# Reordered split of operands into high and low parts at the start, the second norm and the end of a two-block transformer kernel

## What was changed

There are four parts.

- The first norm: all four blocks of normed rows have buffers of their own; VectorE takes one more of the eight row groups of the fourth modulation product, ScalarE makes its square root once ahead, and the column work, the splits and the split of the first weights stand in another order on both engines. A DMA of bias windows waits for the first weights and no longer for x.
- The second norm: a bank now holds one block of columns of all four row blocks, ScalarE takes the odd column blocks and VectorE the even ones, the products of the first up weights start on the first pair of column blocks, the first weights' high and low parts are made ahead of the norm, and the idle products are gone.
- The expert stage: VectorE makes the low parts of the last activations ahead of those of weight parts 2 and 3. Within the loop the order of VectorE's work stays the same; the loop's boundary moves by two weight parts.
- The end: the high parts of gate halves 0 to 2 are made ahead of ScalarE's last rows and their low parts ahead of the adds, the add of block 2 goes ahead of gate half 3, TensorE's add of the last block goes behind the first transposes, and the last block's rows are stored in two halves.

A few more units of the embedding product move by one place, and one low part ahead of an output weight's is made before it.

```diff
     posi = at(R + 35 * KB, [P, 2, NT], I32, name="posi")
     posf = at(R + 35 * KB + 64, [P, 2, NT], name="posf")
     junk = at(R + 66 * KB, [P, D], name="junk")
-    xn = [at(R + 70 * KB, [P, D], name="xn0"), at(R + 74 * KB, [P, D], name="xn1")]
-
-    xn_mlp = [at(R + 8 * KB, [P, D], name="xn_mlp0"), at(R + 12 * KB, [P, D], name="xn_mlp1")]
+    xn = [at(R + o * KB, [P, D], name=f"xn{i}") for i, o in enumerate((70, 74, 48, 52))]
+
+    xn_mlp = [at(R + o * KB, [P, D], name=f"xn_mlp{i}") for i, o in enumerate((8, 12, 0, 4))]
...
                        else 44 + 2 * (k - 19)) * KB, [P, S], FR, name=f"act_top{k}") for k in range(FB)]
     u_hi = [at(o, [P, KT, 2 * P], FR, name=f"up_hi{i}") for i, o in enumerate((48 * KB, 80 * KB))]
     u_lo = [at(o, [P, KT, 2 * P], FR, name=f"up_lo{i}") for i, o in enumerate((56 * KB, 88 * KB))]
+
+    u_lo_first = at(R + 32 * KB, [P, KT, 2 * P], FR, name="up_lo_first")
...
 
 
-    WARM = {"win": 4, "mT": 12, ("step", 1, 2): 4, "o1": 3, "wout": 6,
-            ("norm", 1, 0): 10, ("norm", 1, 3): 7, "up": 14, ("step", 2, 3): 11, ("step", 2, 4): 8,
+    WARM = {"win": 7, "mT": 12, ("step", 1, 2): 4, "o1": 3, "wout": 6,
+            ("step", 2, 3): 11, ("step", 2, 4): 8,
...
     for n in range(2):
         for t in range(NT):
             product(("wout", n, t))
-    norm_order(1)
-    kept_warm("up")
+    for k in range(KT):
...
             half_done(sp, nb - 1, 11)
             sp.dma_start(pp[:, :, :], pp_d.rearrange("(t p) n -> p t n", p=P)).then_inc(s_ppb, 16)
-            for t in range(NT):
+            for t in range(NT - 1):
                 sp.wait_ge(s_out, t + 1)
                 sp.dma_start(out[0, t * P:(t + 1) * P, :], xo[t % 2][:, :]).then_inc(s_stored[t % 2], 16)
-            for parity in range(2):
-                sp.wait_ge(s_stored[parity], 16 * NT // 2)
+            for n in range(2):
+                cs = slice(n * CW, (n + 1) * CW)
+                sp.wait_ge(s_out, NT + n)
+                sp.dma_start(out[0, (NT - 1) * P:, cs], xo[1][:, cs]).then_inc(s_stored[1], 16)
+            sp.wait_ge(s_stored[0], 32)
...
             link(nc.gpsimd.tensor_copy(relrow[:, nrel:], relrow[:, nrel - 1:nrel].broadcast_to([H, 3 * P - nrel])))
             pool.dma_start(ext_d[:, :], relrow[:, :]).then_inc(s_ext, 16)
             pool.wait_ge(s_ext, 32)
-            for t in range(NT):
-                pool.wait_ge(s_x[t], 16)
+            slot, value = arrives[("win", 0)]
+            pool.wait_ge(ring_in[slot], value)
             window = bass.AP(tensor=ext_d.tensor, offset=ext_d.offset + 1, ap=[[1, P], [3 * P, H], [1, 2 * P]])
             pool.dma_start(biasr[:, :, :], window).then_inc(s_biasr, 16)
...
             b = full(act_e, ("cT",))
             take(fn(cvec[:, :], b[:, 0:8], ACT.Silu), ("cT",))
             copy_out(modrow[0][:, :], ("ada", 0))
+            fn(stat[:, 20:21], eps[:, 0:1], ACT.Sqrt)
             b = full(act_e, ("vecs",))
             fn(vec[:, 8:NV], b[:, 8:NV], ACT.Copy)
             fn(vec[:, VEC1:VEC1 + CWA], b[:, VEC1:VEC1 + CWA], ACT.Copy)
             take(fn(vec[:, VEC2:VEC2 + 2 * FB + 48], b[:, VEC2:VEC2 + 2 * FB + 48], ACT.Copy), ("vecs",))
-            norm(0, squared=lambda: copy_out(modrow[1][:, :], ("ada", 3)), then=lambda t: top(("win", 0), 0) if t == 1 else None)
+            def square0(t):
+
+                act_e.wait_ge(s_x[t], 16)
+                link(fn(junk[:, :], x[:, t, :], ACT.Square, accum_out=stat[:, t:t + 1]))
+                fn(stat[:, 20 + t:21 + t], stat[:, t:t + 1], ACT.Sqrt, scale=1.0 / D, bias=eps[:, 0:1]).then_inc(s_sq, 1)
+
+            def columns0(t):
+
+                label = ("xT", 0, t, 0)
+                b = full(act_e, label)
+                for k in range(4):
+                    a, sh = norm_cols(0, k)
+                    ins = fn(hT[:, k, t * P:(t + 1) * P], b[:, k * P:(k + 1) * P], ACT.Identity, scale=a, bias=sh)
+                take(ins, label)
+
+            square0(0)
+            square0(1)
+            square0(2)
+            copy_out(modrow[1][:, :], ("ada", 3))
+            square0(3)
+            act_e.wait_ge(s_mod, 1)
+            columns0(0)
+            hT_hi(0, 0)
+            top(("win", 0), 0)
+            for t in range(1, NT):
+                columns0(t)
+                hT_hi(0, t)
             top(("win", 0), 1)
             full(act_e, ("xT", 0, NT - 1, 1))
             top(("win", 1), 0)
...
                 if c:
                     full(act_e, ("up", c - 1, 1, gv))
                 elif gv == 0:
-                    full(act_e, ("wout", 1, NT - 1))
+                    half_left(act_e, ("wout", 1), 0)
                 else:
                     act_e.wait_ge(s_tlo, 2 * NT)
                 fn(u_hi[gv][:, :, :], up_half(c, gv), ACT.Copy).then_inc(s_uhi, 1)
 
-            norm(1, then=lambda t: up_hi(0, 0) if t == 2 else None)
+            up_hi(0, 0)
+            for t in range(NT):
+                act_e.wait_ge(s_xr, NT + t + 1)
+                k = NT + t
+                link(fn(junk[:, :], x[:, t, :], ACT.Square, accum_out=stat[:, k:k + 1]))
+                fn(stat[:, 20 + k:21 + k], stat[:, k:k + 1], ACT.Sqrt, scale=1.0 / D, bias=eps[:, 0:1]).then_inc(s_sq, 1)
+            for p in range(KT // 2):
+                k = 2 * p + 1
+                label = ("xT", 1, k)
+                b = full(act_e, label)
+                a, sh = norm_cols(1, k)
+                fn(hTs[0][:, k, :], b[:, :], ACT.Identity, scale=a, bias=sh)
+                take(fn(hT[:, k, :], b[:, :], ACT.Identity, scale=a, bias=sh), label)
+                taken(act_e, ("xT", 1, k - 1))
+                fn(hTs[0][:, k - 1, :], hT[:, k - 1, :], ACT.Copy).then_inc(s_thi, 1)
             up_hi(0, 1)
 
             def act_hi(k):
...
                     take(fn(fgate[t % 2][:, n * CW:(n + 1) * CW], b[:, :], ACT.Sigmoid), label)
 
-            last_rows(0)
             gate_top(0)
             gate_top(1)
+            gate_top(2)
+            last_rows(0)
             last_rows(1)
-            gate_top(2)
             square(0)
             square(1)
             columns(0)
...
             slot = arrived(("ada", 3))
             wv = part(slot, 0, KT, CW)
             b = acquire(("ada", 3))
-            for k in range(KT // 2):
+            for k in range(KT // 2 - 1):
                 mm(b[:, :], srep[:, k, :], wv[:, k, :], start=k == 0, stop=False)
...
                 taken(pe, ("oT", 1, t))
             for n in range(2):
                 project(("wout", n), lambda t: ("wout", n, t), of(hT_top[1]), of(hT_low))
-            norm(1)
-            keep_warm("up")
-
-            b = acquire(("up", 0, 0, 0))
+            for t in range(NT):
+                pe.wait_ge(s_xn, NT + t + 1)
+                for k in range(KT):
+                    label = ("xT", 1, k)
+                    b = bank[bank_of[label][0]] if t else acquire(label)
+                    ins = tr(b[:, t * P:(t + 1) * P], xn_mlp[t][:, k * P:(k + 1) * P])
+                    if t == NT - 1:
+                        publish(ins, label)
+
+            first_up = [None, None]
+
+            def first_up_hi(p):
+
+                for b2 in range(2):
+                    if p == 0:
+                        first_up[b2] = acquire(("up", 0, b2, 0))
+                    for k in (2 * p, 2 * p + 1):
+                        mm(first_up[b2][:, :], u_hi[0][:, k, b2 * P:(b2 + 1) * P], hTs[0][:, k, :], start=k == 0, stop=False)
+
+            def first_up_lo(p):
+
+                pe.wait_ge(s_tlo, NT + p + 1)
+                for b2 in range(2):
+                    for k in (2 * p, 2 * p + 1):
+                        mm(first_up[b2][:, :], u_hi[0][:, k, b2 * P:(b2 + 1) * P], hTs[1][:, k, :], start=False, stop=False)
+
             pe.wait_ge(s_uhi, 1)
-            pe.wait_ge(s_thi, 2 * NT)
-            for k in range(KT):
-                mm(b[:, :], u_hi[0][:, k, 0:P], hTs[0][:, k, :], start=k == 0, stop=False)
-            pe.wait_ge(s_tlo, 2 * NT)
-            for k in range(KT):
-                mm(b[:, :], u_hi[0][:, k, 0:P], hTs[1][:, k, :], start=False, stop=False)
+            for p in range(KT // 2):
+                pe.wait_ge(s_thi, NT + p + 1)
+                first_up_hi(p)
+                if p:
+                    first_up_lo(p - 1)
+            first_up_lo(KT // 2 - 1)
             pe.wait_ge(s_ulo, 1)
-            for k in range(KT):
-                ins = mm(b[:, :], u_lo[0][:, k, 0:P], hTs[0][:, k, :], start=False, stop=k == KT - 1)
-            publish(ins, ("up", 0, 0, 0))
+            for b2 in range(2):
+                for k in range(KT):
+                    ins = mm(first_up[b2][:, :], u_lo_first[:, k, b2 * P:(b2 + 1) * P], hTs[0][:, k, :], start=False, stop=k == KT - 1)
+                publish(ins, ("up", 0, b2, 0))
             for c in range(FB // 2):
-                for gv in range(2):
+                for gv in range(0 if c else 1, 2):
                     pe.wait_ge(s_ulo, 2 * c + gv + 1)
...
```

(117 more changed lines are left out.)

## What the kernel has to compute

```python
# first block
mod = silu(c) @ w_ada + b_ada
sh_a, sc_a, g_a, sh_m, sc_m, g_m = split(mod, 6)
h = modulate(rmsnorm(x, g_attn_norm), sh_a, sc_a)
proj = h @ w_in
...
x = x + g_a * (concat(o_mla, o_ca) @ w_out)
h = modulate(rmsnorm(x, g_mlp_norm), sh_m, sc_m)
u = causal_dwconv(h @ w_up, conv_w, conv_b)
gate, val = split(u, 2)
x = x + g_m * ((silu(gate) * val) @ w_down)
# second block
...
x = x + moe(rmsnorm(x, g_ffn_norm))      # 4 of 32 experts for each row
gate = sigmoid(rmsnorm(x, g_ple_norm) @ w_ple_gate)
x = x + (p @ w_ple_proj) * gate
```

## The kernel as it stood

| | |
|---|---|
| median of 3 runs | 2267.93 us (2262.88 to 2270.87) |
| the profiled execution | 2266.95 us, span 2265.1 us |
| TensorE matmul busy | 2189.1 us (97%) |
| VectorE busy | 1808.4 us (80%) |
| ScalarE busy | 1452.5 us (64%) |
| GpSimd busy | 460.0 us (20%) |
| DMA | 560.41 MB, mean 247 GB/s |
| granted TensorE clock, mean | 0.989 |

### Profiler output for the unedited kernel

How to read it: one execution, slowest core, us unless ns; L and a number is a source line. 1 busy time by engine, 2 the same in 40 slices (tenths; PEclk the granted TensorE clock), 3 DMA queues, 4 the chain that set the end, 5 groups by cost and what they waited for, 6 DMA issues and landing times.

```text
span 2265.1 us, 31476 instructions
## 1 busy us (share of the span) xinstructions
PE 2189.1 (97%) x10432; PEld 1781.3 (79%) x10432; DVE 1808.4 (80%) x1804; ACT 1452.5 (64%) x1703; POOL 460.0 (20%) x329
## 2 busy tenths in 40 slices
PE   5999999999999999998999999999999999999988
PEld 3877677888888887776888888888888888888856
DVE  6876746555633676868999999999999999999965
ACT  4356724333414345436888888888888888888853
POOL 1012000000000000112334332332342343334410
PEclk8999999999999999999999999999999999999999
DMA  9440312323112321158999999999999999999960
GB/s 350 144 180 1 131 62 87 112 83 104 66 65 77 126 75 38 47 210 303 401 394 401 388 381 398 383 385 394 385 386 397 374 394 386 383 393 374 376 225 38
DMA packets 185161, 560.41 MB, mean 247 GB/s; under 512 B 12991, under 2 KB 37474, under 8 KB 185093
## 3 DMA queue, kind: packets, MB, share of 16 engines
q1 hardware_dynamic: 172901, 525.74, 60.7%
q0 software_dynamic: 12192, 33.76, 5.8%
HBM read 543.18 MB, written 26.23 MB: 251 GB/s over the span
## 4 chain that ended last, share of the span: by engine, by line
PE 70%; SPq 12%; DVE 10%; issue 3%; ACT 3%; DMA 2%; POOL 0%; DVEq 0%; ACTq 0%; POOLq 0%
PE bank L2142 9%; PE bank L2148 9%; PE bank L2144 9%; SPq L861 8%; PE bank L1691 6%; PE bank L1693 6%; PE bank L1692 6%; PE bank L1670 4%; PE bank L1922 3%; PE bank L1923 3%; PE bank L1921 3%; SPq L847 3%; PE bank L2137 3%; PE bank L2135 3%; PE bank L2136 3%
## 5 line engine op out<-in xcount | busy, mean ns | idle before, releaser
L2880 DVE TENSOR_TENSOR w_lo<-stage,w_hi 128x2048 fp32r<-128x2048 f32 x396 | 909.1, 2352 | 13.8 <-ACT w_hi L1465 12.9
L1465 ACT ACTIVATE w_hi<-stage 128x2048 fp32r<-128x2048 f32 x396 | 744.2, 1915 | 58.5 <-DMA stage<-in_w_down 36.1
L2142 PE MATMUL bank<-w_hi,xeT_hi 128*128 128x512 f32 x768 | 239.7, 393 | 0.1
L2144 PE MATMUL bank<-w_hi,xeT_lo 128*128 128x512 f32 x768 | 236.6, 389 | 0.0
L1051 POOL PARTITION_BROADCAST bias_all<-bias_raw x134 | 211.9, 1649 | 6.3 <-DMA bias_raw<-in_b_up_gate 5.1
L2148 PE MATMUL bank<-w_lo,xeT_hi 128*128 128x512 f32 x768 | 205.5, 389 | 0.0
L1693 PE MATMUL bank<-half_top,hT_low 128*128 128x512 f32 (+1 forms) x480 | 187.4, 390 | 0.0
L2144 PEld LDWEIGHTS bank<-w_hi,xeT_lo 128*128 128x128 f32 x768 | 144.2, 188 | 30.2
L2148 PEld LDWEIGHTS bank<-w_lo,xeT_hi 128*128 128x128 f32 x768 | 144.1, 188 | 30.2 <-DVE w_lo L2880 0.3
L1691 PE MATMUL bank<-half_top,hT_top 128*128 128x512 f32 (+1 forms) x416 | 162.4, 390 | 2.0 <-DVE ring_low L2334 0.6
L2142 PEld LDWEIGHTS bank<-w_hi,xeT_hi 128*128 128x128 f32 x768 | 141.6, 188 | 28.3 <-issue 0.9
(11 more groups left out here) (499 smaller groups left out, 4443.0 us busy)
## 6 DMA issues: line engine op xcount, KB each, us to landing
stage<-in_w_up_gate SPq DMA_DIRECT2D x264, 1024.0 KB, 17.5
stage<-in_w_down SPq DMA_DIRECT2D x132, 1024.0 KB, 20.0
ring<-in_w_ada SPq DMA_DIRECT2D x12, 2048.0 KB, 9.6
ring<-in_w_up SPq DMA_DIRECT2D x22, 1024.0 KB, 7.6
ring<-in_w_in SPq DMA_DIRECT2D x10, 2048.0 KB, 8.5
ring<-in_w_out SPq DMA_DIRECT2D x4, 2048.0 KB, 10.3
ring<-in_w_down SPq DMA_DIRECT2D x4, 2048.0 KB, 8.1
stage<-in_w_ple_gate SPq DMA_DIRECT2D x4, 1024.0 KB, 17.4
```

The lines of the kernel that those rows point to most:

```text
L1465: fn(w_hi[top_of(h)][:, :], src[:, :], ACT.Copy).then_inc(s_hi, 1)
L2142: mm(bank[b][:, :], hi[:, k0 + k, :], wh[:, k, at_[b]:at_[b] + CW], start=first and k == 0, stop=False, skip_group_check=banks[0] < 4)
L2144: mm(bank[b][:, :], lo[:, k0 + k, :], wh[:, k, at_[b]:at_[b] + CW], start=False, stop=False, skip_group_check=banks[0] < 4)
L2880: tt(w_lo[h][:, :], stage[h][:, :], w_hi[top_of(h)][:, :].bitcast(FP), ALU.subtract).then_inc(s_lo, 1)
```

## Measured

New time over old: 0.9862, so faster.

The changed kernel takes 2240.03 us (median of 4 runs, 2234.61 to 2240.89) against 2267.17 us before (median of 4 runs in all, 2262.88 to 2270.87). The two medians lie 27.1 us apart. The ratio to before is 0.9862, 95% interval 0.9828 to 0.9896, which is 31 us less, between 24 and 39 us, where 20.9 us less were forecast. The profiled execution took 2239.85 us, with a span of 2238.0 us and a mean granted clock of 0.995 (0.989 before).

A forecast was written before the change was run, and what follows sets the result against it. TensorE, busy 97% of the span, was taken as the bound, with gains only where it waits: end 10.4, second norm 6.5, first norm 5.5 us. 2267.9 - 22.4 + 1.5 = 2247.0 us, range 2239 to 2257.

The forecast's parts named there:

- the three places: The first norm, the second norm and the end: the only places where TensorE waits and the change can win.
- the sum of the removed waits: End 10.4 us, second norm 6.5 us and first norm 5.5 us, together 22.4 us less.
- its term for the first norm: Start: four row buffers and an earlier weight split let the first product start near 46 us, not 51.30: 5.5 us less.
- its term for gates, last rows, adds and store: End: gate copies 3.7 us, gate splits and the third block's normed rows 2.5 us, two half stores 0.5 us.
- Second norm: Last output product to first up product, 15.2 us before: products in step with the column blocks save about 6.5 us.
- its strongest danger: Lower clock at the second norm without idle products; start and end meet DMAs: gains under 5 us, 2264 us; no own chance.
- Low activations ahead of two weight splits: End: with two of four weight splits behind the low activations, the last down products start about 3.7 us earlier.
- The forecast of 3.7: End: last rows no longer stand behind 3.70 us of gate copies, made during the down products: 3.7 us less.
- The third block's rows: End: gate splits ahead of the third block's add halve and the 1.9 us wait for its normed rows goes: 2.5 us.
- the shorter store: End: storing the last rows in two halves gives 0.5 us.
- The 1.5 us taken off for the expert sums: End: earlier adds meet the expert sums' transfers, landing 4.3 to 10.4 us after issue at 2186 us: 1.5 us lost.
- The loop: Expert loop: its order of work stays, so it was given no gain.

## Review

### Why the prediction was right in its places and too small in its sum

**The main cause.** The change is about 27 us faster because TensorE, busy 97% of the span, no longer waits at three places that its work could not hide (the start, the second norm, the end), and because in these traces it runs at full clock at four places where it ran near the lower level before. By the two traces the 27.1 us are: 6.0 us until the first product, 2.8 us more until the second norm, 5.9 us in the second norm, 1.9 us until the twelfth pass of the expert loop, 4.5 us lost in the later passes, 3.9 us until the last block's down products start, 1.4 us within them, and 9.7 us behind them. About 7 us of this are the clock. The parts were also timed one by one: with the new first norm alone the kernel took 2257.0 us against 2263.8 (8.2 us by the ratio, 6.8 between the medians), with the new second norm alone 2260.0 us (4.8 and 3.8), with the new end alone 2252.5 us (12.2 and 11.3). Together that is 25.2 us by the ratios, against 31 us for the whole (24 to 39), and 21.8 us by the medians, against 27.1. Each part's interval is about 4 us to either side, so the gains add up within the noise; a few us that come only with all parts together are neither shown nor excluded.

**Forecast: 2247 us, 20.9 us less.** The direction and the three places were right, the size was too small: the ratio of 0.9862 puts the changed kernel at 2236.6 us for a kernel of 2267.9 us, just below the range of 2239 to 2257, and its own median, 2240.0 us, lies at the range's lower end. The step that failed is the sum of the removed waits. It gave each wait its length and nothing else, while the products behind four of them also ran near the lower clock; the only place where the forecast spoke of the clock was the second norm, as a danger. So its term for the first norm, 5.5 us, measured 8.9 us up to the second norm, and its term for gates, last rows, adds and store, 6.7 us, measured 9.7 us. It also took off 1.5 us that were not due. All its terms came to 22.4 us; the same places measured 29.7 us, of which this profiled execution lost 2.7 us again in between.

**First norm, forecast 5.5 us: right in mechanism, sized too small by the clock.** Four row buffers and the weight split behind the first block brought the first product from 51.30 to 45.28 us, 6.0 us (44.94 to 46.21 us in the five profiled executions with the new first norm, 51.30 to 51.77 us in the three with the old). But the last output product of the block ends 8.9 us earlier. Most of the other 2.8 us is the clock: in the kernel before 17 products ran in the first 5.70 us, at a granted clock of 0.54, and 29 in the changed kernel at 1.00; twelve products at 0.19 us each are 2.3 us. The three added idle products are not the likely reason, as one execution with four instead of seven had full clock too (25 products in 5.10 us, clock 1.00). Whether the new order as such brings the clock up is not shown: it was full in all five profiled executions with the new first norm, and lower in two of three with the old one (0.54 and 0.62); the third, with the new end alone, has exactly the old instructions up to there and ran them at full clock. So these 2.3 us may be in part luck of the profiled execution. The Trainium skill, "TensorE: Matmul & The Clock Gate", Part 1, says that the number of products a kernel runs at the lower clock varies from run to run of the same kernel. The traces agree: the old first products started at 0.54 in one execution and at 1.00 in another.

**Second norm, forecast 6.5 us: right.** From the last output product to the end of the first two up banks it takes 20.3 us instead of 26.2, 5.9 us less, and 5.8 us less with this part alone. The forecast named as its strongest danger that TensorE falls to its lower clock there without the idle products. It did fall for a while (0.92 over the norm's 20 us, four products in 1.71 us at 335.79 us that take 1.09 at full clock). An execution of the changed kernel with four idle products at the start kept full clock there and took 18.8 us, so the price was about 1.4 us and not the gain.

**Low activations ahead of two weight splits, forecast 3.7 us: right in this trace, but not a constant.** The wait fell from 4.72 to 0.79 us and the down products start 3.9 us earlier behind the loop; with this order alone put back the start moved from 5.70 to 8.93 us behind the first bias product. What it is worth depends on how far VectorE is behind when the loop ends. With the old order the first down product came 9.6, 8.9 and 8.8 us behind the first bias product in three executions in which VectorE began its last four weight splits 0.8 to 1.6 us ahead of that bias product; in a fourth (new first norm alone), where it began them 4.2 us ahead, it came after only 6.2 us, against 5.7 with the new order. Behind the longer wait the clock falls as well: the down products took 12.5 us before, 13.5 us with the order put back, 11.1 us in the changed kernel. A long wait is not needed for it: with the new end alone they took 13.0 us, at 0.60, with TensorE busy throughout.

**Gates, last rows, adds and store, forecast 3.7 + 2.5 + 0.5 = 6.7 us: measured 9.7 us.** From the bias products behind the last down products to the end it takes 72.5 us in every profiled kernel with the old order of gates and adds (to within 0.4 us), and 62.8 to 62.9 us in every one with the new. Putting all of this back at once gave 72.52 us again. The pieces within it are read from the two traces; none was put back by itself:

- The products of the last rows start 2.0 us earlier, as TensorE's wait of 1.95 us for ScalarE's second last-rows activation is gone. The forecast of 3.7 took all of the gate copies, but TensorE's bias products hid 1.9 us of them already.
- The first eight of these products ran at a clock of 0.68 behind that wait and now run at 1.00: 1.7 us, which the forecast left out. That 2.0 and 1.7 make its 3.7 is luck.
- From there to the first gate product it is 1.6 us less. All sixteen transposes stood behind both last-row additions, and TensorE then waited 1.40 us for the low parts of the columns. Now the first eight transposes stand between the two additions and that wait is gone; the forecast has no term for this.
- The third block's rows give 2.1 us (forecast 2.5).
- From there to the end it is 2.3 us, of which 0.6 us is the shorter store (3.1 us from the last result to the end of the span before, 2.5 us now; forecast 0.5) and 1.7 us is the clock, which no longer falls in the wait between the first two gate products (0.61 there before, 1.00 now).

The gate splits ahead of the first adds, 4.5 us long, cost TensorE nothing in the kernel before: the first block's normed rows were ready at 2203.70 us, 3.5 us ahead of their transposes at 2207.24. In the changed kernel those rows are ready 1.8 us ahead of their transposes, so that with the transposes moved forward the splits had to go as well (an estimate from these lines: left where they were, they could have cost up to 2.7 us).

**The 1.5 us taken off for the expert sums.** They were read at their old time, 2186 us, against adds moved forward by the whole gain. The copies move with the loop, and their issue came 13.9 us earlier too:

```profile
L1101 POOL DMA_DIRECT2D x<-moe_sum x4: 582/592/602, 2172.2 to 2173.8; - x4
DMA to landing us min/median/max: 5.4/7.1/9.2
```

With 5.4 us for the quickest, the first can land at about 2177.6 us (an estimate from these two lines), and the first add started at 2178.29 us, behind TensorE's product and not behind a transfer. There is little left there: by this estimate a still earlier add would meet the copy.

**The loop, forecast at nothing.** Its order of work is the same and its steady pass takes 34.46 us in both. The changed kernel's profiled execution lost 4.5 us more than the old one from the twelfth pass on, in waits for weights. It isn't the change: a kernel with the same loop but four idle products ran this stretch in 687.5 us, and over eight profiled executions, with old and new order of the loop's boundary alike, it lies between 687.5 and 692.6 us. Why the passes lose this time in some executions stays open. So do the 1.9 us gained between the second norm and the twelfth pass: they have no run of their own, and there the same instructions differed by 1.7 us between two executions.

### What to carry to other kernels

When a change removes waits of the engine that sets the time, ask of each wait what the clock costs behind it: in the traces here the products at four places lost 7.1 us to the lower clock (2.3, 1.4, 1.7 and 1.7 us) beside some 22 us of waits and earlier starts, and of the 2.3 us it isn't shown that the change won them. At the end of a program walk the chain of the engine that sets the time, and not only the engine that is late: here 4.5 us of splits ahead of the first add looked like a cost and were none, because TensorE had other work until long after the add, while the order of TensorE's own two last pieces cost 1.6 us. A piece of work that is read as fixed in time (a transfer of sums, here) is mostly fixed only against its own producer, so compare in times counted from a shared event.

### What the runs showed of the hardware that was not expected

The clock at one and the same place differs between executions with the same instructions: the old first products ran at 0.54 in one and at 1.00 in another. One execution of the changed kernel with gates, last rows, adds and store put back took 2263 us where four others took 2246 to 2249: it lost 15 us between the second norm and the loop, where the clock was 0.73 from 900 to 950 us with TensorE busy for 48.4 of the 50 us (1.00 in the same stretch of the changed kernel). The wait that came ahead of a lower clock was as short as 1.9 us: behind the wait for the third block's rows eight transposes took 1.65 to 1.97 us in the four executions with the old order of gates and adds, and 1.03 to 1.04 us in the four with the new. Transfers that stay inside the loop's slack in one execution (687.5 us for twenty passes and the rest of the last) miss it by up to 5 us in another, at the same order of work. VectorE's backlog when the loop ends differs as well, by 3.4 us between two executions of the old order, and shows once more in the start of the last down products.
